# Products of the identity with itself on TensorE, ahead of awaited products of a gated delta rule and at the head of two FFN sublayers

### What is the reference?

```python
def trunk(x, ...):
    for i in range(DEPTH):                       # 2
        x = x + 0.5 * rmsnorm(swiglu(rmsnorm(x, ng[0]), ...), ng[1])
        y = pool_mixer(...) if i % 2 == 0 else gated_deltanet(...)
        x = x + rmsnorm(y, ng[3])
        x = x + 0.5 * rmsnorm(swiglu(rmsnorm(x, ng[4]), ...), ng[5])

def gated_deltanet(h, ...):                      # 16 value heads, 8 key heads, 128 wide
    proj = h @ w_in                              # 1024 -> 6176
    q, k, v = split(silu(short_conv(proj[..., :4096])))
    q, k = l2norm(q), l2norm(k)
    o, s_new = chunk_gated_delta(q, k, v, beta, g, s0)
    o = rmsnorm(o, norm_w) * silu(z)
    return o @ w_out

def chunk_gated_delta(...):
    lower = where(strict, kb @ k.T * decay, 0)
    t_mat = inverse(eye + lower)
    u, w, attn = t_mat @ vb, t_mat @ (kb * exp(gc)), q @ k.T * decay
    for each chunk:
        v_new = u - w @ state
        o = (q * exp(g)) @ state + attn @ v_new
        state = state * exp(g_last) + k_dec.T @ v_new
```

### What does the change do?

`turn_over` multiplies the 128x128 fp32 identity by itself into a bank of PSUM that is about to be overwritten or isn't in use. Nothing reads these results. It stands in the recurrence before one sum of squares (`l2_sum`, 20 times), one `decay_sum` (12), three `low_products` of group 0 (28, 22, 18), the last `s_inverse` (14) and `s_outputs` of each group (16); and in `first_gate` of sublayers 2 and 5 (16). In three steps `claim` moves ahead of other waits, so that the bank is free before the added products.

```diff
@@ -1035,6 +1035,10 @@
 
         @block.tensor
         def _(pe):
+            def turn_over(bank, times):
+                for _ in range(times):
+                    pe.matmul(bank[:, 0:P], ident, ident, start=True, stop=True)
+
             def add_square(r, n):
                 mt, hf = TILES[n]
                 pe.wait_ge(y_sq, 16 * r + n + 1)
@@ -1085,6 +1089,8 @@
                 for hf in range(2):
                     pe.wait_ge(op_hi, a + 2)
                     freed(0, hf)
+                    if r in (2, 5) and hf == 0:
+                        turn_over(acc[0][:, 0, :], 16)
                     products(0, hf, w_h, hhi, h_hi)
                     if hf == 0 and late is not None:
                         late()
@@ -1353,6 +1359,11 @@
 
                 bank = [acc[1][:, 0, :], acc[1][:, 1, :]] + [a[:, :] for a in aux]
 
+                def turn_over_unused(times):
+                    for wait in held[E2]:
+                        pe.wait_ge(*wait)
+                    turn_over(bank[E2], times)
+
                 def part(b, h, rows_of=P, width=P):
                     return bank[b][0:rows_of, h * width:(h + 1) * width]
 
@@ -1388,20 +1399,26 @@
                             last.then_inc(tail_ps, 1)
                         elif step == "l2_sum":
                             i = 4 * g + c % 8
+                            claim(C1, nq_ln, i + 1)
+                            if i == 0:
+                                turn_over(bank[C1], 20)
                             pe.wait_ge(nq_sq, i + 1)
-                            claim(C1, nq_ln, i + 1)
                             pe.matmul(bank[C1][:, 0:SEQ], ones_mean, sqn[:, 0:SEQ], start=True, stop=True)
                             claim(C0, nq_ln, i + 1)
                             pe.matmul(bank[C0][:, 0:NR], ones_mean, sqn[:, SEQ:T], start=True, stop=True).then_inc(nq_ms, 1)
                         elif step == "decay_sum":
                             if n == 0:
                                 pe.wait_ge(gates_ready, 2)
+                            if n == 1:
+                                turn_over_unused(12)
                             claim(C1, *((eg_r, m + 1) if c else (dec_b, n + 1)))
                             for h in range(4):
                                 last = pe.transpose(part(C1, h), gates[:, GC, c, 4 * g + h:4 * g + h + 1].broadcast_to([P, P]), ident)
                             last.then_inc(gcb_ps, 1)
                         elif step in ("low_products", "att_products"):
                             z = 0 if step == "low_products" else 1
+                            if g == 0 and z == 0:
+                                turn_over_unused((28, 0, 22, 18)[c])
                             if c == 0:
                                 pe.wait_ge(nq_done, 4 * g + 2 * z + 2)
                             claim((C0, C1)[z], (low_r, att_r)[z], n + 1)
@@ -1501,8 +1518,10 @@
                                 last = pe.matmul(part(C0, z), k_s.rearrange("p h t -> p (h t)"), pairs(kv[:, :, z, SEQ:T]), start=True, stop=True)
                             last.then_inc(s_pe, 1)
                         elif step == "s_inverse":
+                            claim(E0, s_act, s_act_at(g, "inverse"))
+                            if g == GROUPS - 1:
+                                turn_over(bank[E0], 14)
                             pe.wait_ge(su_r, g + 1)
-                            claim(E0, s_act, s_act_at(g, "inverse"))
                             pe.transpose(part(E0, 0), U_s, ident).then_inc(s_pe, 1)
                         elif step == "s_kdec":
                             claim(C1, skdec_r, g + 1)
@@ -1536,9 +1555,10 @@
                             claim(E2, svn_r, g + 1)
                             pe.matmul(part(E2, 0), U_s, r_s, start=True, stop=True).then_inc(s_pe, 1)
                         elif step == "s_outputs":
+                            claim(E3, s_act, s_act_at(g, "out"))
+                            turn_over(bank[E3], 16)
                             pe.wait_ge(svn_r, g + 1)
                             pe.wait_ge(s_act, s_act_at(g, "queries"))
-                            claim(E3, s_act, s_act_at(g, "out"))
                             pe.matmul(bank[E3][:, 0:4 * NR], ident, qS.rearrange("p h t -> p (h t)"), start=True, stop=False)
                             pe.matmul(part(E3, 0), vn_s, att_s, start=False, stop=True).then_inc(s_pe, 1)
                         elif step == "s_o_norm":
```

### What did one profiled run look like?

The page is one execution under the profiler, slowest core; times in us unless marked ns, Lnnn a source line. Parts: engine busy times, 40 slices in busy tenths (PEclk is TensorE's granted clock), DMA queues, the critical chain, the costliest instruction groups (busy, mean ns, idle before and its releaser), DMA issues. The chain is left out here.

```text
span 2381.8 us, 45306 instructions
## 1 busy us (share of the span) xinstructions
PE 2259.5 (95%) x17755; PEld 2175.2 (91%) x17755; DVE 1599.2 (67%) x3011; ACT 1066.7 (45%) x2180; POOL 1094.0 (46%) x841
## 2 busy tenths in 40 slices
PE   7999999799999999999998799999998988999998
PEld 6999999599999999999997798888887888999998
DVE  5785585978585787855855665857665347776585
ACT  4453344444353454434446546364552325444353
POOL 2665653056665636656542013041224533665562
PEclk9999999799999999999998899999999998999999
DMA  4233323013324222333223243525445341332322
GB/s 127 80 94 103 107 80 113 22 54 97 117 89 124 89 80 81 94 103 107 73 72 92 74 130 108 141 72 142 133 130 169 114 156 45 98 103 87 96 85 78
DMA packets 298701, 235.61 MB, mean 99 GB/s; under 512 B 45531, under 2 KB 288884, under 8 KB 298203
## 3 DMA queue, kind: packets, MB, share of 16 engines
q1 hardware_dynamic: 298491, 232.72, 32.4%
HBM read 207.22 MB, written 27.93 MB: 99 GB/s over the span
## 5 line engine op out<-in xcount | busy, mean ns | idle before, releaser
L895 POOL TENSOR_TENSOR w_l<-raw,w_h 128x512 fp32r<-128x512 f32 (+1 forms) x424 | 529.0, 1268 | 310.2 <-ACT w_h L1629 310.0
L895 POOL TENSOR_TENSOR w_l<-wsum,w_h 128x512 fp32r<-128x512 f32 x216 | 332.7, 1548 | 365.9 <-ACT w_h L1629 365.9
L1150 PE MATMUL acc<-hid,w_h 128*128 128x272 f32 x2432 | 463.0, 289 | 12.1 <-DVE y L2237 12.1
L1629 ACT ACTIVATE w_h<-raw 128x512 fp32r<-128x512 f32 (+1 forms) x576 | 323.0, 585 | 171.4 <-PE acc L1150 112.7
L1150 PEld LDWEIGHTS acc<-hid,w_h 128*128 128x128 f32 x2432 | 384.6, 189 | 13.8 <-issue 13.7
L1150 PE MATMUL acc<-hid,w_l 128*128 128x272 f32 x1216 | 350.6, 288 | 0.0
L2239 DVE TENSOR_TENSOR y<-acc,y 128x272 f32<-128x272 f32 x192 | 84.8, 441 | 253.6 <-PE acc L1150 230.9
L1629 ACT ACTIVATE w_h<-wsum 128x512 fp32r<-128x512 f32 x216 | 134.9, 624 | 260.1 <-DVE wsum L2174 244.2
L1150 PEld LDWEIGHTS acc<-hid,w_l 128*128 128x128 f32 x1216 | 230.0, 189 | 0.0
L1340 PE MATMUL acc<-hhi,dhi 128*128 128x272 f32 (+1 forms) x1040 | 197.9, 312 | 19.1 <-POOL hlo L1026 4.3
L2158 DVE TENSOR_TENSOR w_l<-raw,w_h 128x512 fp32r<-128x512 f32 x152 | 173.8, 1152 | 34.8 <-ACT w_h L1629 32.9
(11 more groups left out here) (343 smaller groups left out, 5949.3 us busy)
## 6 DMA issues: line engine op xcount, KB each, us to landing
raw<-in_w_ffn_gate_dram SPq DMA_DIRECT2D x44, 1024.0 KB, 5.3
raw<-in_w_ffn_up_dram SPq DMA_DIRECT2D x44, 1024.0 KB, 5.4
raw<-in_w_ffn_down_dram SPq DMA_DIRECT2D x48, 768.0 KB, 4.2
wraw<-in_dn_w_in_dram SPq DMA_DIRECT2D x48, 512.0 KB, 4.8
raw<-in_w_ffn_down_dram SPq DMA_DIRECT2D x16, 512.0 KB, 3.3
room<-in_state_delta_dram SPq DMA_DIRECT2D x16, 512.0 KB, 5.1
out_delta_sample_dram<-room SPq DMA_DIRECT2D x16, 512.0 KB, 4.8
wraw<-in_dn_w_out_dram SPq DMA_DIRECT2D x16, 512.0 KB, 4.3
```

The source lines that it names most:

```text
L895: pool.tensor_tensor(w_l[o % RING][:, 0:n, :], source(step, i), w_h[o % RING][:, 0:n, :].bitcast(F), ALU.subtract)\
L1150: last = pe.matmul(acc[m][:, hf, 0:HT], w[o % RING][:, k % HK4, :], hid[:, k, z, cols(hf)], start=(k == 0 and j == 0), stop=(k == step.til ...
L1629: act.activation(w_h[o % RING][:, 0:n, :], source(step, i), ACT.Copy).then_inc(op_hi, 1)
```

### How fast was the old version?

| what | value |
|---|---|
| time, median of 3 | 2379.91 us |
| the profiled execution: its own time, and its span | 2383.87 us, 2381.8 us |
| TensorE's granted clock, mean of the span | 0.978 of full |
| PE busy / weight loads busy | 2259.5 us (95%) / 2175.2 us (91%) |
| DVE / ACT / POOL busy | 1599.2 (67%) / 1066.7 (45%) / 1094.0 us (46%) |
| DMA, mean | 99 GB/s |

### Did it help?

Change in run time: +0.59%.

The changed kernel takes 2395.62 us (median of 5 runs, 2393.14 to 2399.44) against 2380.16 us before in the same runs: 1.0059 times the time before, 95% interval 1.0046 to 1.0072. It is slower by some 14 us, where 5.5 us less were forecast. The profiled execution took 2399.44 us, its span is 2397.7 us.

What follows compares the result with a forecast made beforehand. TensorE, busy in 95% of the span, was taken as the bound; 18 us of clock saved, less 14.5 of overhang, plus 2 vanishing in later waits, gave about 5.5 us saved: 2374.5 us, 8 times in 10 between 2366 and 2380.5.

Steps and rivals of the forecast that it cites:

- which wait belongs to which product: Recurrence: 28, 20, 22, 18, 14 and 12 products set against waits of 3.6, 2.56, 2.99, 2.35, 1.98 and 1.57 us.
- clock returned behind the three `low_products`: Half of each low-clock stretch behind these filled waits was to be saved: 1.7, 3.0 and 1.7 us.
- the overhang of the others: Added products outlast the waits they fill: some 11 us in all, and 3.4 more at the fourth `s_outputs`.
- the saving: Half of each low-clock stretch behind a filled wait, in the recurrence and at the two heads: some 18 us.
- the 2 us that vanish in later waits: Some 2 us of the overhang were to vanish in later waits that other engines end.
- the clock's return is kept: With waits filled the clock stays at 1.00; the some 18 us this saves counted in full in the net.
- strongest way to the other side: ScalarE and VectorE set the pace, faster products only wait longer, overhang stays: 2386 us; only chance stated, 0.08 slower.
- The price of one product: One added identity product on TensorE is a quarter of a 512-column one: 0.21 us each.
- The overhang at the fourth `s_outputs`: The fourth `s_outputs` hardly waits, so its 16 added products cost 3.4 us.
- the heads of the two sublayers: ScalarE paces the products there; waits up to 4.1 us hold the added products, about 2 us saved.
- an overhang of 1.7 and a return of 3.2: At `l2_sum`: 20 products take 4.3 us against a wait of 2.56; the clock gives back 3.2 us.

### Why was the prediction wrong?

**The main cause.** 78 of the 210 identity products stand ahead of products that were not waiting: 12 ahead of the second `decay_sum`, 28 and 22 ahead of `low_products` of chunks 0 and 2, 16 ahead of the fourth `s_outputs`. There they are plain work for the engine that bounds the kernel; the traces show TensorE's program pushed back by 2.68, 6.25, 4.91 and 3.58 us at these places, 17.4 us in all, and 1.7 us of it coming back. What the filled waits of the recurrence gained (6.5 us) went again at two products that wait for VectorE's solve (7.0 us), so these 78 products stand for nearly all of the 16.5 us that the recurrence lost. With these four groups taken out and the others kept, the kernel took 0.9998 of the time before (0.9986 to 1.0009), where the full change took 1.0059: the whole loss goes with them. Alone, with the others taken out, they cost 1.0042 (1.0027 to 1.0057), some 4 us less. Those are found at the first sum of squares: the 12 products at `decay_sum`, 5 us ahead of it, are mostly absorbed in its wait and keep the clock up, so that TensorE wins 2.7 us there; in the full change 20 identity products of its own take the same wait, and the two groups together lose 1.4 us. So the 12 are a loss only beside the 20.

**The step that failed first: which wait belongs to which product.** The prediction set 28, 22, 18 and 12 products against waits of 3.6, 2.99, 2.35 and 1.57 us, and so had 1.7, 3.0 and 1.7 us of clock returned behind the three `low_products`. It had taken the waits of one source line in order of time for those of the chunks that the change names. In group 0 that line serves four `low_products` and four `att_products`. In order of the program, chunk 0 did not wait, chunk 1 waited 3.65 us (it got no products), chunk 2 did not wait, chunk 3 waited 2.99 us (it got the 18); the 2.35 us belong to `att_products` of chunk 1 and the 1.57 us to the fourth `decay_sum`, not the second. Counting the line's rows in the timeline beside the loop would have shown it. Corrected by the prices of the prediction alone, 78 products without a wait are 78 x 0.21 = 16.4 us, the overhang of the others is 5.4 us and the saving 14.5 us; with the 2 us that vanish in later waits the sum is some 5 us slower, not 5.5 us faster. That is a third of the 14 us measured; the larger part of the rest belongs to the next step.

**The second step: that the clock's return is kept.** Even with the 28, 22 and 18 products moved to the waits that the prediction meant, the kernel was slower by some 4 us, 1.0018 (1.0008 to 1.0029), where 5.5 us less were forecast; 1.5 and 3.6 us of that are 12 and 16 products that still filled no wait, so the rest brought about nothing. Part of what TensorE wins at one wait it loses at a later one that another engine ends. In the changed kernel the two products that take VectorE's solve by DMA lost 4.4 and 2.6 us, where the prediction had 2 us vanish in its favour. With 16 products ahead of only the first three `s_outputs` the kernel took 0.9992 (0.9981 to 1.0003). TensorE won 2.1 us at the first, but VectorE's solve ended when it had before (its last copy began at 1514.87 us against 1514.92), so TensorE stood 2.65 us at the product that takes it and the clock fell behind that wait; the gain at the second `s_outputs`, 1.0 us, was kept. How much of the missing gain at the corrected places goes this way stays open: in that trace the same two products took back 1.5 us. The prediction had this as its strongest way to the other side (2386 us), but the range, up to 2380.5 us, left it out.

**What held.** The price of one product was 0.223 us against 0.21 forecast. The clock did stay at 2.4 GHz behind every wait of the recurrence that was really filled: the sum of squares took 1.02 us instead of 2.08. The overhang at the fourth `s_outputs` was foreseen at 3.4 us and measured 3.58. At the heads of the two sublayers the change gained 0.5 and 0.3 us, where about 2 were forecast; TensorE still waits 2.7 us there, in four waits, for ScalarE's high parts.

**A term that was missed.** Products that wait for a bank begin late. With the 12 at `decay_sum` removed, the 20 at `l2_sum` began 1.67 us into the wait, since ScalarE still read the bank; they delayed the sum by 3.7 us and the clock returned 3.0, where the prediction had an overhang of 1.7 and a return of 3.2.

### What carries over to other kernels?

Filler work on the bounding engine pays only where a wait takes it up: walk the timeline in program order, find which pass of a loop idles, and see that the filler's own bank is free by then and that it ends before the wait does. Filler further ahead of a wait can pay too (12 products, 5 us ahead, won 2.7 us), but only where the awaited result does not come later with it, as it did behind the 28 products ahead of `low_products` of chunk 0. Even at the right place, ask what ends the next wait: where that is another engine's chain, a higher clock can make TensorE only wait there, and the chain itself is what must start sooner, which no run here tried. The Trainium skill says the same in "Perfetto Trace Analysis", section "Optimization Strategy" (find what blocks a gap and make those dependencies start sooner or finish faster). Here the kernel with the highest mean clock, 0.990, was slower than the one with 0.978.

### What did the runs show of the hardware?

Waits of the same length have different ends. Before the change TensorE waited 2.75, 2.77 and 2.77 us at the first three `s_outputs`: behind the first it was at 1.2 GHz at once and for some 6 us, behind the second it ran at 2.4 GHz for about 1.2 us and then at 1.2 GHz for some 3, and behind the third the clock did not fall at all. And where a wait of 2.62 us for VectorE's weights (to 1369.5 us) was followed by full speed before, the same wait of 2.61 us in the changed kernel was followed by 1.2 GHz and 1.4 us of loss. In the last FFN sublayer, behind the change, a wait of 2.74 us (to 2045.7 us) was followed by full speed before, and the same wait of 2.72 us by 1.2 GHz and 1.9 us of loss. So single microseconds between two traces of such a kernel need not be a change's doing.

The Trainium skill describes, in "TensorE: Matmul & The Clock Gate", section "HAM oscillation — how this bites in real kernels", how a wait between two stretches of products lets the clock drop so that the next stretch starts slow. This trace agrees: 0.60 of full clock over the 2 us around the end of a wait of 3.03 us in the changed kernel.
